# Selector products for bias and sample rows: float32, or float32r on a high and a low part

### What is the reference?

```python
h = rmsnorm(x, g_norm1) * (1 + sc1) + sh1
proj = h @ w_in
q, k, vm, o, ig, fg, u, vs = split_cols(proj, IN_SIZES)
```

### What was edited?

The selectors become float32r. ScalarE's copy of a thin product is now rounded to float32r (`thin_hi`); VectorE subtracts it from bank 6 and gets the rest (`thin_low`, into `thin_lo`); the selector product is two float32r products, on the low part and then on the high part (`spread`). The steps at which the thin products and turns stand are moved, and so are the reads in VectorE's order; `x_lo(8)` stands ahead of the third bias row. `thin_lo` takes the place of four constants (triangles and masks), which GpSimd makes later, in its turn of tile 9.

```diff
 
 
 TURNS = [("m", 0), ("x", 0)] + [(kind, n) for n in range(1, N_BIAS) for kind in "ms"]
-THIN_AT = {(3, 5): 0, (5, 7): 1, (6, 3): 2, (6, 7): 3}
-TURN_AT = {(3, 7): 0, (4, 4): 1, (6, 1): 2, (6, 3): 3, (6, 5): 4, (6, 7): 5, (7, 1): 6, (7, 3): 7}
+THIN_AT = {(3, 5): 0, (5, 7): 1, (6, 4): 2, (7, 1): 3}
+TURN_AT = {(3, 7): 0, (4, 4): 1, (6, 2): 2, (6, 4): 3, (6, 7): 4, (7, 1): 5, (7, 4): 6, (7, 6): 7}
+LATE_CONSTS_AT = 9
 N_TURNS = len(TURNS)
 ROWS = list(range(NT))
 
...
 
 
         ident, ones = new("ident", [P]), new("ones", [P])
-        after, upto = new("after", [P]), new("upto", [P])
-        mask_ts, mask_st = new("mask_ts", [P]), new("mask_st", [P])
-        rowsel = new("rowsel", [P])
+        LATE = take(4 * P * 4)
+        after, upto, mask_ts, mask_st = (place(n, [P, P], F32, LATE + i * P * 4)
+                                         for i, n in enumerate(("after", "upto", "mask_ts", "mask_st")))
+        thin_lo = place("thin_lo", [P, WIN], F32R, LATE)
+        rowsel = new("rowsel", [P], F32R)
         half = new("half", [32])
         prm = new("prm", [NPRM])
         row_c = new("row_c", [NROW])
...
         ss, ms, rstd = new("ss", [NT]), new("ms", [NT]), new("rstd", [NT])
         rs_row = new("rs_row", [OWN])
         H_T = take(2 * OWN * 4)
-        h_t, rowsel_s = place("h_t", [P, 2, OWN], F32, H_T), place("rowsel_s", [P, P], F32, H_T)
+        h_t, rowsel_s = place("h_t", [P, 2, OWN], F32, H_T), place("rowsel_s", [P, P], F32R, H_T)
         v_picked = [place(f"v_picked{h}", [P, P], F32, H_T + (h + 1) * P * 4) for h in range(H - 1)] + [new("v_picked3", [P])]
         xs_sq, xs_sum, xs_ms, xs_r = new("xs_sq", [KT]), new("xs_sum", [1]), new("xs_ms", [1]), new("xs_r", [1])
         hs, hs2 = new("hs", [KT]), new("hs2", [KT, 2])
...
         w_arg, w_x = new("w_arg", [TO, 4, H]), new("w_x", [TO, 4, H])
         CN_AT = take(H * PN * 4)
         CN, thin_sb = place("CN", [P, H, PN], F32, CN_AT), place("thin_sb", [P, WIN], F32, CN_AT)
+        thin_hi = place("thin_hi", [P, WIN], F32R, CN_AT)
         den, hss, hms, hr = (new(n, [TO, 4, H]) for n in ("den", "hss", "hms", "hr"))
         bst, mv = new("bst", [TO, H, 6]), new("mv", [TO, H, 2])
         lnv, lnr = new("lnv", [TO, H]), new("lnr", [TO, H])
...
 
             link(pool.memset(ident[:, :], 0.0))
             select(ident, ALU.not_equal, 1.0, 0, 1, -1).then_inc(sem("ident"), 1)
-            for t, v in ((half, -0.5), (ones, 1.0), (after, 1.0), (upto, 1.0), (mask_ts, MASKED),
-                         (mask_st, MASKED), (rowsel, 0.0), (rowsel_s, 0.0)):
+            for t, v in ((half, -0.5), (ones, 1.0), (after, 0.0), (upto, 0.0)):
                 ins = pool.memset(t[tuple(slice(None) for _ in t.shape)], v)
             link(ins)
-            select(after, ALU.is_gt, 0.0, 0, 1, -1).then_inc(sem("consts"), 1)
-            select(upto, ALU.is_ge, 0.0, 0, -1, 1).then_inc(sem("consts"), 1)
-            select(mask_ts, ALU.is_gt, 0.0, 0, -1, 1).then_inc(sem("consts"), 1)
-            select(mask_st, ALU.is_gt, 0.0, 0, 1, -1).then_inc(sem("consts"), 1)
-
-            for r, rows in enumerate((rowsel, rowsel_s)):
+            for r, (made, rows) in enumerate(((after, rowsel), (upto, rowsel_s))):
                 for g in range(4):
-                    link(select(rows, ALU.not_equal, 1.0, -32 * g - r, 1, 0))
-                pool.sem_inc(sem("consts"), 1)
+                    link(select(made, ALU.not_equal, 1.0, -32 * g - r, 1, 0))
+                pool.tensor_copy(rows[:, :], made[:, :]).then_inc(sem("consts"), 1)
+
+            def late_consts():
+
+                pool.wait_ge(sem("turn_ps"), N_TURNS)
+                for t, v in ((after, 1.0), (upto, 1.0), (mask_ts, MASKED), (mask_st, MASKED)):
+                    ins = pool.memset(t[:, :], v)
+                link(ins)
+                select(after, ALU.is_gt, 0.0, 0, 1, -1).then_inc(sem("consts"), 1)
+                select(upto, ALU.is_ge, 0.0, 0, -1, 1).then_inc(sem("consts"), 1)
+                select(mask_ts, ALU.is_gt, 0.0, 0, -1, 1).then_inc(sem("consts"), 1)
+                select(mask_st, ALU.is_gt, 0.0, 0, 1, -1).then_inc(sem("consts"), 1)
 
             load_rows(0)
             load_rows(1)
...
                     root(n)
                     if n + 2 < NT:
                         load_rows(n + 2)
+                if t == LATE_CONSTS_AT:
+                    late_consts()
                 if t == ROWS_FROM:
                     pool.wait_ge(sem("xs_ms"), 1)
                     power("xs_r", xs_r[:, :], xs_ms[:, :], 1)
...
                 if n > 0:
                     act.wait_ge(sem("turn_ps"), max(i for i, u in enumerate(TURNS) if u[0] != "x" and u[1] == n - 1) + 1)
                 w = CW if THIN[n][0] == "ada" else win(THIN[n][1])[1]
-                act.activation(thin_sb[:, 0:w], bank[6][:, 0:w], ACT.Copy).then_inc(sem("thin_sb"), 1)
+                dst = thin_sb if THIN[n][0] == "ada" else thin_hi
+                act.activation(dst[:, 0:w], bank[6][:, 0:w], ACT.Copy).then_inc(sem("thin_sb"), 1)
 
             def x_hi(t, ks=slice(0, KT)):
 
...
                 if t < NT - 1:
                     x_hi(t + 1)
                 now = [THIN_AT[p] for p in THIN_AT if p[0] == t]
-                for n in now[:-1]:
+                early = [THIN_AT[p] for p in THIN_AT if p[0] == t and p[1] <= 2]
+                for n in early:
                     thin_out(n)
                 for n in ROWS_BESIDE[t]:
                     square(n)
                 if t + 2 < NT:
                     load_x(t + 2)
-                for n in now[-1:]:
+                for n in now[len(early):]:
                     thin_out(n)
                 if t == NP:
                     own_hi(2)
...
                     ve.wait_ge(sem("small_in"), 48)
                     link(tt(bias[:, 2 * HW:KVG], bias[:, 2 * HW:KVG], row_c[:, R_BG:R_BG + NG], ALU.add))
 
+            def thin_low(n):
+
+                ve.wait_ge(sem("thin_sb"), n + 1)
+                w = win(THIN[n][1])[1]
+                tt(thin_lo[:, 0:w], bank[6][:, 0:w], thin_hi[:, 0:w].bitcast(F32), ALU.subtract).then_inc(sem("thin_lo"), 1)
+
             def sample_read(w):
 
                 ve.wait_ge(sem("turn_ps"), TURNS.index(("s", 1 + w)) + 1)
...
             mod_cols(14)
             shifts()
             mod_cols(15)
+            thin_low(1)
             mod_cols(16)
             mod_read(1)
             mod_cols(17)
             x_lo(7)
             sample_read(0)
             mod_cols(18)
+            thin_low(2)
+            mod_cols(19)
             mod_read(2)
-            mod_cols(19)
             sample_read(1)
             mod_cols(20)
+            thin_low(3)
+            mod_cols(21)
+            x_lo(8)
             mod_read(3)
-            mod_cols(21)
-            sample_read(2)
             done, finished = 22, 0
             for t in range(7, NP):
                 for i in range(COLS_AT[t]):
                     mod_cols(done)
                     done += 1
-                    if i == 0:
+                    if i == 0 and t > 7:
                         x_lo(t + 1)
+                    if t == 7 and i == 1:
+                        sample_read(2)
                     if finished < 2 * (t - 6) and finished < 13:
                         finish_tile(finished)
                         finished += 1
...
                 kind, j = THIN[n]
                 if n > 0:
                     pe.wait_ge(sem("thin_sb"), n)
+                if n > 1:
+                    pe.wait_ge(sem("thin_lo"), n - 1)
                 if kind == "ada":
                     pe.wait_ge(sem("kv_evac"), 3)
                     pe.wait_ge(sem("c_silu"), 1)
...
                              tile_position=(0, g))
                 ins.then_inc(sem("thin_ps"), 1)
 
+            def spread(rows, w):
+
+                mm(bank[7][:, 0:w], rows[:, :], thin_lo[:, 0:w], start=True, stop=False)
+                return mm(bank[7][:, 0:w], rows[:, :], thin_hi[:, 0:w], start=False, stop=True)
+
             def turn(n):
 
                 i = TURNS.index(("m", n))
...
                     for b in range(CW // P):
                         ins = pe.transpose(bank[7][:, b * P:(b + 1) * P], thin_sb[:, b * P:(b + 1) * P], ident[:, :])
                 else:
-                    pe.wait_ge(sem("consts"), 6)
-                    w = win(THIN[n][1])[1]
-                    ins = mm(bank[7][:, 0:w], rowsel[:, :], thin_sb[:, 0:w], start=True, stop=True)
+                    pe.wait_ge(sem("consts"), 2)
+                    pe.wait_ge(sem("thin_lo"), n)
+                    ins = spread(rowsel, win(THIN[n][1])[1])
                 ins.then_inc(sem("turn_ps"), 1)
 
             def sample_turn(n):
 
                 pe.wait_ge(sem("mod_done"), TURNS.index(("s", n)))
-                w = win(THIN[n][1])[1]
-                mm(bank[7][:, 0:w], rowsel_s[:, :], thin_sb[:, 0:w], start=True, stop=True).then_inc(sem("turn_ps"), 1)
```

(6 more changed lines are left out.)

### What did one profiled run look like?

One profiled execution on the slowest core, in us unless ns is written; L12 is line 12 of the kernel. 1 busy time (PEld: TensorE's weight loads), 2 busy tenths in 40 slices (PEclk: granted clock), 3 DMA queues, 4 the chain that ended last, 5 costly groups with the idle time before them and its releaser, 6 DMA issues.

```text
span 504.2 us, 9671 instructions; the slowest of 8 cores (500.8 to 504.2 us)
## 1 busy us (share of the span) xinstructions
PE 491.7 (98%) x3711; PEld 467.2 (93%) x3711; DVE 398.6 (79%) x804; ACT 237.3 (47%) x436; POOL 126.4 (25%) x177
## 2 busy tenths in 40 slices
PE   5999999999999999999999999999999999999994
PEld 4899897789999998999999999999999999999994
DVE  3886978779998757956798885998877777787972
ACT  3454342233443144637457674655555456444540
POOL 4000134335453010012454293221231111111110
PEclk9799999999999999999999999999999999999998
DMA  7983999588886112395435555465556975168802
GB/s 191 322 283 89 279 327 278 188 256 297 281 289 228 43 42 85 112 281 171 127 126 155 180 195 204 141 212 194 196 199 204 336 252 178 51 202 273 304 1 85
DMA packets 30366, 99.06 MB, mean 196 GB/s; under 512 B 4208, under 2 KB 6384, under 8 KB 30320
## 3 DMA queue, kind: packets, MB, share of 16 engines
q1 hardware_dynamic: 24976, 80.94, 49.8%
q0 software_dynamic: 3184, 11.28, 6.8%
q10 hardware_dynamic: 2160, 6.21, 4.0%
HBM read 96.84 MB, written 1.58 MB: 195 GB/s over the span
## 4 chain that ended last, share of the span: by engine, by line
PE 96%; DMA 2%; DVE 1%; SPq 0%; ACT 0%; issue 0%; DVEq 0%
PE banks L1817 17%; PE banks L1818 17%; PE banks L1819 17%; PE banks L1737 10%; PE banks L1738 10%; PE banks L1739 10%; PE banks L1752 3%; PE banks L1753 2%; PE banks L1861 2%; PE banks L1757 2%; DMA kw_raw<-kvg 2%; PE banks L1692 1%; PE banks L1661 1%; DVE y_sb L1643 0%; PE banks L1923 0%; PE banks L1908 0%
## 5 line engine op out<-in xcount | busy, mean ns | idle before, releaser
L1817 PE MATMUL banks<-h_hi,w_lo 128*128 128x260 f32 (+1 forms) x480 | 136.7, 285 | 0.0
L1818 PE MATMUL banks<-h_lo,w_hi 128*128 128x260 f32 (+1 forms) x480 | 135.5, 282 | 0.0
L1819 PE MATMUL banks<-h_hi,w_hi 128*128 128x260 f32 (+1 forms) x480 | 135.3, 282 | 0.0
L1222 DVE TENSOR_TENSOR w_lo<-raw,w_hi 128x1024 fp32r<-128x1024 f32 (+1 forms) x92 | 110.4, 1201 | 24.6 <-ACT w_hi L848 24.1
L848 ACT ACTIVATE w_hi<-raw 128x1024 fp32r<-128x1024 f32 (+1 forms) x92 | 95.3, 1037 | 66.2 <-PE banks L1819 58.5
L1737 PE MATMUL banks<-kw_hi,xp_lo 128*128 128x512 f32 (+2 forms) x312 | 101.5, 325 | 0.0
L1738 PE MATMUL banks<-kw_lo,xp_hi 128*128 128x512 f32 (+2 forms) x312 | 99.7, 319 | 0.0
L1739 PE MATMUL banks<-kw_hi,xp_hi 128*128 128x512 f32 (+2 forms) x312 | 99.6, 319 | 0.0
L1818 PEld LDWEIGHTS banks<-h_lo,w_hi 128*128 128x128 f32 x480 | 90.6, 189 | 0.0
L1819 PEld LDWEIGHTS banks<-h_hi,w_hi 128*128 128x128 f32 x480 | 90.5, 188 | 0.0
L1817 PEld LDWEIGHTS banks<-h_hi,w_lo 128*128 128x128 f32 x480 | 90.3, 188 | 0.0
(11 more groups left out here) (351 smaller groups left out, 843.1 us busy)
## 6 DMA issues: line engine op xcount, KB each, us to landing
raw<-w_up SPq DMA_DIRECT2D x44, 512.0 KB, 4.2
col_w<-ada_cols SPq DMA_DIRECT2D x43, 512.0 KB, 6.6
x_rows<-xr POOLq DMA_DIRECT2D x16, 512.0 KB, 7.2
raw<-w_in SPq DMA_DIRECT2D x16, 512.0 KB, 4.1
raw<-w_down SPq DMA_DIRECT2D x16, 448.0 KB, 5.6
xp_both<-xT ACTq DMA_DIRECT2D x11, 512.0 KB, 5.9
kw_raw<-kvg SPq DMA_DIRECT2D x8, 516.0 KB, 13.7
raw<-w_out SPq DMA_DIRECT2D x8, 512.0 KB, 4.5
```

The lines of the kernel that those rows point to most:

```text
L1222: tt(w_lo[W_SLOT[r]][:, 0:n, :], raw[r % RAW_SLOTS][:, 0:n, :], w_hi[W_SLOT[r]][:, 0:n, :].bitcast(F32), ALU.subtract).then_inc(sem("lo_do ...
L1817: mm(out, wlo[:, kw, :], xhi[:, kx, :], start=start and n == 0, stop=False)
L1818: mm(out, whi[:, kw, :], xlo[:, kx, :], start=False, stop=False)
L1819: ins = mm(out, whi[:, kw, :], xhi[:, kx, :], start=False, stop=stop and n == len(ks) - 1)
```

### What were the times without the change?

| What | Value |
|---|---|
| Time, median of 2 runs | 504.17 us (504.02 to 504.33) |
| Time of the profiled execution | 505.9 us |
| Its span on the slowest core; all cores | 504.2 us; 500.8 to 504.2 us |
| TensorE (PE) busy | 491.7 us, 98% |
| VectorE (DVE) busy | 398.6 us, 79% |
| ScalarE (ACT), GpSimd (POOL) busy | 237.3 us, 126.4 us |
| PE's share of the chain that ended last | 96% |
| Longest wait of PE | 3.7 us, once, for the first `kw_hi` |
| 77 to 88 us: PE, DVE busy; granted clock | 11.00 us, 9.09 us; 1.00 |
| 88 to 99 us | 11.00 us, 7.95 us; 1.00 |
| 99 to 110 us | 11.00 us, 8.45 us; 1.00 |
| 110 to 121 us | 11.00 us, 11.00 us; 1.00 |

### What was expected?

The prediction took TensorE to bound the kernel where the change acts. Selector products falling from 3.5 to 2.0 us, with subtractions, late constants and start costing nothing, gave a 1.5 us gain: 502.7 us, between 501.4 and 504.3 us.

### Faster or slower?

About level: a run takes 0.2% less time than it did.

The changed kernel takes 503.55 us (median), the kernel before 504.33 us in the same sessions; the ratio is 0.998, with a 95% interval from 0.9971 to 0.9989. One disturbed run of 544.75 us is left out of the ratio.

What follows compares the result with a forecast made beforehand.

Steps and rivals of the forecast that it cites:

- TensorE bounds the stretch with the change: Between 84 and 121 us TensorE is busy all the time at full granted clock, with no waits showing.
- The six products hold TensorE for 2.0 us instead of 3.5: Selector products: six float32 ones take 3.5 us, twelve float32r ones 2.0 us, removing 1.5 us from the path.
- Low parts of the rows ready in time for the selector products: Turns move one to three steps of 1.43 us later, so VectorE's low parts should be ready when TensorE comes.
- The three stops that were named as the way to a slower kernel: Each of three low parts about a microsecond late on VectorE: TensorE stalls three times, about 506 us.
- Tile 8's low part, moved ahead of the third bias row, is ready in time: Done at 113.2 us before, needed about 115 us; taken ahead it ends some 3 us earlier.
- VectorE's idle time takes up the 1.5 us of subtractions, and no other term enters the sum: Three subtractions, 1.5 us, fit VectorE's idle 3.83 and 1.74 us before bias copies; nothing else changes in TensorE's stream.
- Late constants and a shorter start cost nothing: GpSimd's later masks are needed only past 190 us; shorter start work lies beside the first weight transfer wait: no cost.

### Why was the prediction nearly right, and where it missed?

The main cause of the measured outcome: six selector products that had been float32 hold TensorE for 1.58 us less as pairs of float32r products (the two tiles that they stand beside took 28.64 us before and 27.06 after), and a wait of TensorE for VectorE at tile 9 gives 0.38 us of it back. The net of 1.20 us in the trace agrees with the timed ratio of 0.998 (0.9971 to 0.9989), about 1.0 us.

- **TensorE bounds the stretch with the change.** Right. It was busy without a gap from 77 to 121 us before, and with only the places changed and the products left in float32 the kernel took 504.40 us against 504.52.
- **The six products hold TensorE for 2.0 us instead of 3.5.** Right. The 512-column row went from 0.86 to 0.47 us, the 264-column one from 0.45 to 0.24, and 1.58 us were measured where 1.5 was forecast. The forecast spoke of two passes to a float32 product; what the profile shows is two records. A float32 product of 512 columns cost as much as 3.7 float32r products (0.86 to 0.23 us). The Trainium skill, "FP8 and Floating Point Precision", section "TensorE Precision Notes", says of true FP32 "4 passes through PE array"; the trace agrees roughly, with two records of 0.43 us each where a float32r product has one of 0.23. By four passes of 0.23 us a row would have cost 0.92 us and two products 0.46, a gain of half, and 0.86 to 0.47 was seen.
- **Low parts of the rows ready in time for the selector products.** Right: the first was written from 85.08 us on and used at 88.67 us, and the two tiles that hold these products took 1.58 us less, so nothing in them waited. The three stops that were named as the way to a slower kernel did not come.
- **Tile 8's low part, moved ahead of the third bias row, is ready in time.** Right: relative to tile 6's start it came 2.6 us earlier than before (3 us were forecast). With it back in its old place TensorE stopped for it, tile 7 grew by 0.56 us, and the whole by 0.25 us.
- **VectorE's idle time takes up the 1.5 us of subtractions, and no other term enters the sum.** This is the step that failed. TensorE stopped for 0.31 us at the start of tile 9, because VectorE's low part of that tile came late, and tile 9 took another 0.07 us. Before the change that low part was ready 2.2 us ahead of TensorE. Two things used this up.

  First, VectorE works in its program's order, so a read that is moved later holds back all that stands behind it: with the moves alone VectorE was idle for 5.24 us ahead of the first bias copy (3.83 before), and tile 9's low part came 0.7 us later.

  Second, TensorE was 1.6 us earlier at tile 9, and VectorE did not gain with it. Its reads did come 1.2 us earlier, but the third subtraction stands behind the last of these waits. It had to wait 0.86 us for ScalarE's copy, which now stood behind ScalarE's copies of tile 6 and its high part of tile 8, and with the subtraction itself this cost 1.3 us, 0.1 more than was gained. From there on VectorE was busy without a break.

  So 1.6, 0.7 and 0.1 us add up to 2.4 us, more than the slack, and with 0.14 us from the end on VectorE to the start on TensorE the stop follows. The forecast had looked at the slack of tile 8 and not at that of tile 9, and it took idle time ahead of the first and the third bias copy for all three subtractions.
- **Late constants and a shorter start cost nothing.** Borne out together with the moves, with the products in float32: ratio 0.9998 (0.9983 to 1.0012).
- **The time.** 502.7 us were forecast and 503.55 measured, inside the range of 501.4 to 504.3. The forecast gain was 1.5 us; about 1.0 us was timed, and 1.2 us stand in the trace. The 0.38 us of the stop are the part that is explained; the other part lies within the interval of the timing.

Two kernels show what the stop was worth. With tile 9's low part one pair of column products earlier, tiles 8 and 9 were back at 11.31 and 11.30 us and the kernel took 503.00 us. With the new products and late constants and none of the moves it took 502.88 us, ratio 0.9964 (0.9949 to 0.9979), and tile 9's low part was again ready 2.2 us early, since VectorE's last wait of note was for a row of TensorE that came 1.4 us earlier as well. So the moves were not needed for the gain. In that kernel the second subtraction stood ahead of a pair of column products. It was done 1.8 us before TensorE used it, and the pair takes 2.3 us, so behind the pair it would, as an estimate, stop TensorE for about 0.5 us; this was not tried.

### What carries over to other kernels?

When the bounding engine gets faster, work out the slack of every later hand-over to it, not only of the next. A slack shrinks by what was gained unless the feeding engine comes earlier by as much. Here VectorE did so when its last wait was for TensorE (the slack stayed at 2.2 us), and did not when its last wait was for a copy queued on ScalarE (the slack was gone). An in-order engine's idle time can take up extra work only where it lies ahead of that work, and moving a read later to give it time moves everything behind it too. Where start-up scatters by more than the change is worth, compare the lengths from one fixed product to the next, on all cores; here they resolved 0.03 us where spans of cores differed by 3 us.

### What did the runs show of the hardware?

- A float32 product shows as two matmul records. In 512 columns they took 0.86 us, the float32r product 0.23, so splitting the operand in two and paying both products still nearly halves the time on TensorE (0.47 us), for one subtraction of 0.69 us on VectorE, which here served two rows.
- The thin float32 products, which use a quarter of the array's columns each, go with a longer hold by their successor: the first float32r product behind them took 0.43 us in the chain instead of 0.23 (0.43 to 0.44 us after each of the three thin products for bias rows, in the chain of the kernel before). The float32 selector products left none. No run tried the cause.
- A stop of TensorE of some tenths of a microsecond, with the granted clock at 1.00 throughout, costs 0.07 us more at its restart: the first product takes 0.47 us instead of 0.39, and the tile that starts so takes 11.37 or 11.38 us instead of 11.30 or 11.31, at tile 9 and at tile 8.
- On one core of the changed kernel tile 12 began 0.5 us late (tile 11 took 11.81 us instead of 11.30, tile 12 then 11.53 instead of 11.44): the transfer of its x took 8.4 us from issue to landing, where the median of these transfers on that core is 4.5 us, and the high part, the low part and TensorE followed it one by one. In no other core and no other kernel did these two tiles grow, so it has no share in the explanation; it tells how little slack these loads have.
